# An eighth weight buffer, two waits of the matmul engine moved, and a rotation table made earlier, in a decoder layer on eight cores

## The chip, the cores and the metric

The kernel runs on the 8 cores of one Trainium2 chip, each with a matmul engine (PE, its weight loads shown as PEld), a vector engine (DVE), a scalar engine (ACT), a general engine (POOL), a queue engine (SP) and 16 DMA engines. The cores do not talk to each other: every core computes its own 64 of the 512 tokens and reads all weights itself. The metric is the device time of the slowest core in microseconds (us). Cores 0 to 3 are one die, cores 4 to 7 the other.

## The reference, cut to what matters

```python
u = rms_norm(x, norm_mix)
q, k, v, qi, ki, wi, s_in, g_a, g_b = split(u @ w_in)
y_a = sparse_attention(q, k, v, qi, ki, wi * scale, rel_bias)   # index scores, top 128 keys, softmax over them
y_b = s5_branch(s_in, ...)          # complex diagonal state space, scan over tokens, then a GLU
z = sigmoid(g_a) * (y_a @ w_branch_a) + sigmoid(g_b) * (y_b @ w_branch_b)
x = x + z @ w_out
x = x + cross_attention(rms_norm(x), rms_norm(mem), w_q, w_kv, w_o)
x = x + conv_ffn(rms_norm(x), w_up, conv_w, conv_b, w_down)     # width-3 convolution, silu(a) * b
return rms_norm(x, norm_final)
```

All is float32, SEQ 512, D_MODEL 2048, MEM_LEN 256, D_FF 5632. The weights are some 250 MB, and each core streams them through its on-chip memory once.

## The kernel before, in words

The weights are cut into 257 **units** of mostly 1024 KB (`STREAM`, lines 109 to 124), each one row block of one matrix. SP loads them one after the other in the order `LOADS`, into **places**: a ring of `RING` = 7 buffers of 2048 columns, and, later in the program, parts of other tensors that have become free (`open_slots`, lines 147 to 157: `x_area`, the end of `late`, five parts of `s_area`, two further parts, two of `x_area`). Before a load SP waits until PE has used up the unit that held the place before (L891), or, at the first use of a borrowed place, until the tensor is free (L892 to 903: the five parts of `s_area` wait for `gelu_done`). SP's queue is strictly in order: one load that has to wait holds all behind it.

PE goes through the stages s, (keys, q, q) eight times, (values, ga, ga) eight times, gb sixteen times, wa with the memory units m mixed in, glu, wb, wo with m, cq, co, up, down. A stage of 16 units makes 2048 output features for 66 tokens; a unit of q, ga, gb, wa, wb or wo is 32 narrow matmuls with their weight loads (`feature_unit`). Small **jobs** for the attention and the state-space branch stand between the units at places written by hand: `q_jobs`, `ga_jobs`, `gb_jobs` on PE, and lists that answer to them on ACT (`q_turns`, `ga_turns`) and straight code on DVE and POOL. The state-space branch is done in four quarters q = 0 to 3, each with these steps:

- `powers(q)` on POOL (6 operations of 128x512), then `s5_turn(q)` on PE (turns the powers, L466) and `s5_tables(q)` on ACT (copies them out), which lets POOL begin `powers(q+1)`.
- `s5_past(q)` on PE and ACT, `past(q)` on POOL: the state at the start of the own tokens.
- `s5_drive(q)` on PE and ACT: the inputs of the recurrence, into `bu`.
- `turns(q)`: the rotation table of the quarter (on DVE for 0 and 1, on POOL for 2 and 3). DVE uses `spin` for its two products.
- `unturn(q)`, `scan(q)`, `turn_back(q)` on DVE; the last one sets `states_ready`, on which `s5_out(q)` on PE (L500) waits.

Four buffers of their own are `relu` (two tiles of index scores, 1024 columns; used again for the squares of the memory tokens, a cross-attention query and one tap product of the convolution), `score` (512), `head_out` (256) and `mem_norm` (258), together 2050 columns, just above the 2048 of one ring place.

Of the kernel before, what the change touches and what calls it, by code (L numbers as in the profile page):

```python
# [27 lines left out]
AX_X = mybir.AxisListType.X  # L28
# [3 lines left out]
P = 128  # L32
D = 2048
T = 512
KD = D // P
M = 256
MT = M // P
# [53 lines left out]
RING = 7  # L91
# [83 lines left out]
def layer(nc, wstream, xt, memt, params, xrows, gfinal, b_re, b_im, c_re, c_im, rel, onehot, strips, out):  # L175
    ctx = ExitStack()
    with ctx:  # L177
        def sb(name, shape, dtype=F32):
            return ctx.enter_context(nc.sbuf_tensor(name, [P] + list(shape), dtype))
# [32 lines left out]
        relu = sb("relu", [2, T])  # L212
        score = sb("score", [T])
        head_out = sb("head_out", [2, P])
# [8 lines left out]
        bb_re, bb_im, cc, bbt, pw, pw_t, cs, bu, spin, s5t, lo, vsum, hi, xs = carve(s5_area, *shapes)  # L223
        ends = sb("ends", [2, SB, PRE])
# [38 lines left out]
        mem_norm = sb("mem_norm", [M + MT])  # L263
        mem_sum, mem_sq = mem_norm[:, 0:M], relu
# [5 lines left out]
        cq_f = relu[:, 0, 0:XH * WIN].rearrange("p (h t) -> p h t", h=XH)  # L270
# [5 lines left out]
        taps = [relu[:, :, :].rearrange("p a c -> p (a c)"), window[:, :, :].rearrange("p k t -> p (k t)"), newest]  # L276
# [91 lines left out]
        def _(pe):  # L368
# [97 lines left out]
            def s5_turn(q):  # L466
                def job():
                    pe.wait_ge(sem("powers_ready"), q + 1)
                    for n in range(2):
                        turn(f"powers{q}{n}", pw[:, n, :, :].rearrange("p j t -> p (j t)"), SB)  # L470
                return job
# [191 lines left out]
            q_jobs = {0: [turn_s], 1: [turn_b], 3: [s5_turn(0)], 4: [s5_past(0)], 5: [s5_drive(0)], 6: [s5_turn(1)], 10: [s5_past(1)],  # L663
# [32 lines left out]
            def more_places():  # L696
# [6 lines left out]
                       10: [turn_prob(4)], 11: [turn_prob(5), weigh(4), s5_out(2), s5_drive(3)], 12: [weigh(5)], 15: [s5_out(3)]}  # L703
# [27 lines left out]
            for k in range(HEADS):  # L731
                feature_unit("wa", k, lambda i: ya[:, i, :], wa_bank, wa_ready)
                if k >= 3 and k % 2 == 1:
                    memory_unit(M_WA + (k - 3) // 2)
# [181 lines left out]
        def _(dve):  # L916
# [262 lines left out]
            turn_back(0)  # L1179
            split_low(UNITS["values"][0])  # L1180
# [25 lines left out]
            def mem_squares(i):  # L1206
                dve.wait_ge(sem("mem_sq_done"), i + 1)
                sq = mem_sq[:, :, :].rearrange("p a b -> p (a b)").rearrange("p (k m) -> p m k", k=QUARTER)
                if i == 0:
                    nc.vector.reduce_sum(mem_sum, sq, AX_X).then_inc(sem("mem_sq_read"), 1)  # L1210
                else:
                    step(nc.vector.reduce_sum(score[:, M:2 * M], sq, AX_X))
                    plus(mem_sum, mem_sum, score[:, M:2 * M]).then_inc(sem("mem_sq_read"), 1)
                dve.wait_ge(sem("mem_sq_read"), i + 1)
# [9 lines left out]
            for s in range(SETS):  # L1224
                for r in range(G):
                    n = s * G + r
                    copied(dve, f"dots{s}{r}")
                    if r == 0:
                        ins = nc.vector.tensor_scalar(acc[:, s, :], relu[:, n % 2, :], widx[:, s, r:r + 1], None, ALU.mult)
                    else:  # L1230
                        ins = nc.vector.scalar_tensor_tensor(out=acc[:, s, :], in0=relu[:, n % 2, :], scalar=widx[:, s, r:r + 1],
                                                             in1=acc[:, s, :], op0=ALU.mult, op1=ALU.add)
                    ins.then_inc(sem("weighed"), 1)
                    dve.wait_ge(sem("weighed"), n + 1)
                    if n in (3, 8, 11):
                        split_low(UNITS["values"][2 + n // 5])
                    if n == 5:
                        turns(1)

# [116 lines left out]
            keep_y(2)  # L1356
            normalise(5)
            unturn(3)
            memory(0)
            scan(3)  # L1360
            turn_back(3)
            keep_y(3)
            gelu(0)
            split_memory(0)
# [144 lines left out]
        def _(act):  # L1509
# [96 lines left out]
            q_turns = {1: (turn_b, 0), 3: (s5_tables, 0), 4: (s5_past, 0), 5: (s5_drive, 0), 6: (s5_tables, 1), 10: (s5_past, 1),  # L1606
# [46 lines left out]
            def mem_square(i):  # L1653
                act.wait_ge(sem(f"mem_in{i}"), 16)
                if i:
                    act.wait_ge(sem("mem_sq_read"), i)
                else:
                    act.wait_ge(sem("weighed"), SETS * G)
                nc.scalar.activation(mem_sq[:, :, :].rearrange("p a b -> p (a b)"),
                                     mem_raw[:, i % 3, 1, :, :].rearrange("p k m -> p (k m)"), ACT.Square).then_inc(  # L1660
                    sem("mem_sq_done"), 1)
# [56 lines left out]
            memory(0)  # L1718
# [3 lines left out]
            act.dma_start(gfin, gfinal).then_inc(sem("gfin_in"), 16)  # L1722
            gelu(0)
            split_memory(0)
# [20 lines left out]
            for t in range(MT):  # L1745
                copy(vct[:, t, :], mv_bank[t][:, :], mem_norm[:, M + t:M + t + 1]).then_inc(sem("mem_values"), 1)

# [388 lines left out]
```

## Time and profile before

| what | value |
|---|---|
| time, median of 2 runs | 843.79 us (842.58 to 845.0) |
| time of the profiled execution | 845.22 us |
| its spans, slowest core 7 / fastest core 4 | 843.4 us / 834.8 us |
| PE busy on core 7 | 738.8 us (88%) |
| DMA | 257.06 MB, mean 305 GB/s |

The span is what the slowest core's instructions cover; the time has 1.8 us more around it. A busy PE is not a PE at its peak, since matmuls overlap and their ends are modelled. The row PEclk of the page is TensorE's granted clock in tenths, DMA the share of the 16 DMA engines' time in which they moved something. The kernel's stages lie in the span of core 7 like this: s until 57 us, keys and q until 139, values and ga until 210, gb until 280, wa to wo with the memory units until 412, cross attention until 458, up and down to the end.

### The profile page before, as it was taken

How to read it: one execution, taken by the hardware profiler on the slowest of the kernel's cores; microseconds unless marked ns; L12 is line 12 of the kernel's file. 1: busy time of each engine (PE TensorE's matmuls, PEld its weight loads, DVE VectorE, ACT ScalarE, POOL GpSimd, SP SyncE). 2: the span in 40 equal slices, each digit the busy share in tenths (PEclk: the TensorE clock that was granted, in tenths of full speed). 3: DMA queues.
4: the chain of work that ended last, by engine and by line, in shares of the span. 5: the costliest groups of instructions: out<-in, count | busy, mean ns of one | idle time of the engine just before them, and what ended most of it. 6: DMA issues, size and time to landing. Idle time of an engine off the chain costs nothing.

```text
span 843.4 us, 21348 instructions; the slowest of 8 cores (834.8 to 843.4 us)
## 1 busy us (share of the span) xinstructions
PE 738.8 (88%) x9820; PEld 492.1 (58%) x9820; DVE 290.8 (34%) x487; ACT 140.8 (17%) x244; POOL 204.7 (24%) x300
## 2 busy tenths in 40 slices
PE   6998999999899699999678999999998897665764
PEld 5877888688678699888666555555522242111111
DVE  7973236798535833621113121213030042000001
ACT  7821212312123213320111010000000001000000
POOL 0888878856050000000000012122121031000000
PEclk9998999999888688888998999999999999999999
DMA  8968788679999499999999999999999999999994
GB/s 255 318 170 251 232 263 278 227 239 317 321 338 314 144 324 333 320 336 325 331 341 337 328 327 345 341 333 327 339 340 336 326 339 340 340 322 341 342 336 174
DMA packets 42266, 257.06 MB, mean 305 GB/s; under 512 B 4832, under 2 KB 4832, under 8 KB 14400
## 3 DMA queue, kind: packets, MB, share of 16 engines
q1 hardware_dynamic: 40032, 250.85, 89.6%
q10 hardware_dynamic: 2144, 4.85, 2.4%
q8 instruction: 77, 1.26, 0.6%
q14 instruction: 13, 0.11, 0.1%
HBM read 254.37 MB, written 1.18 MB: 303 GB/s over the span
## 4 chain that ended last, share of the span: by engine, by line
PE 35%; DMA 28%; issue 1%; DVE 1%; ACT 0%; DVEq 0%; SPq 0%; ACTq 0%
PE bank L396 35%; DMA s_area<-wstream 16%; DMA keys_area<-wstream 8%; DMA ring<-wstream 4%; PE bank L432 0%; DVE s_rows L932 0%; DVE queries L1443 0%; DVE queries L936 0%; DVE late L1505 0%; DVE small L1432 0%; ACT queries L1798 0%; ACT acc L1759 0%; DVEq L177 0%; SPq L875 0%; DVE late L926 0%
## 5 line engine op out<-in xcount | busy, mean ns | idle before, releaser
L1813 POOL TENSOR_TENSOR relu<-queries,par 128x1024 f32<-128x1024 f32 (+1 forms) x6 | 16.2, 2702 | 415.6 <-DVE queries L936 415.6
L396 PE MATMUL bank<-ring,acc 128*32 128x512 f32 (+1 forms) x960 | 102.9, 551 | 6.2 <-DMA ring<-wstream 6.2
L1813 POOL TENSOR_TENSOR s_area<-s_area 128x512 f32<-128x512 f32 (+9 forms) x106 | 95.7, 903 | 27.8 <-ACT s_area L1518 20.1
L396 PEld LDWEIGHTS bank<-window,ring 128*64 128x64 f32 x2816 | 90.0, 143 | 19.5 <-issue 18.8
L396 PE MATMUL bank<-window,ring 128*64 128x66 f32 x2816 | 95.4, 229 | 3.5 <-issue 3.5
L396 PE MATMUL bank<-x_area_parts,ring_parts 128*128 128x256 f32 (+1 forms) x352 | 85.4, 358 | 0.0
L396 PEld LDWEIGHTS bank<-ring,acc 128*32 128x32 f32 x960 | 45.6, 110 | 56.0 <-issue 39.3
L396 PE MATMUL bank<-ring_parts,x_area_parts 128*128 128x512 f32 x224 | 69.6, 418 | 7.8 <-DVE late_parts L1025 7.8
L396 PE MATMUL bank<-s_area,acc 128*32 128x512 f32 (+1 forms) x720 | 73.7, 537 | 2.6 <-DMA s_area<-wstream 2.2
L961 DVE TENSOR_TENSOR ring_parts<-ring,ring_parts 128x1024 fp32r<-128x1024 f32 (+2 forms) x39 | 43.9, 1133 | 62.6 <-ACT ring_parts L1518 62.4
L396 PEld LDWEIGHTS bank<-x_area_parts,ring_parts 128*128 128x128 f32 x352 | 57.8, 208 | 11.0 <-issue 1.7
L1472 DVE TENSOR_SCALAR late<-bank,small 128x512 f32<-128x512 f32 (+1 forms) x6 | 4.2, 706 | 154.6 <-PE bank L396 154.6
L396 PEld LDWEIGHTS bank<-s_area,acc 128*32 128x32 f32 x720 | 32.6, 110 | 38.5 <-issue 26.8
L396 PEld LDWEIGHTS bank<-ring_parts,x_area_parts 128*128 128x128 f32 x224 | 44.5, 206 | 16.4 <-issue 8.0
L396 PE MATMUL bank<-ring,x_area 128*32 128x512 f32 x272 | 34.3, 624 | 20.5 <-DMA ring<-wstream 20.3
L1518 ACT ACTIVATE ring_parts<-ring 128x1024 fp32r<-128x1024 f32 (+2 forms) x41 | 36.4, 893 | 78.7 <-DMA ring<-wstream 78.7
L1418 DVE TENSOR_SCALAR small<-bank 128x3 f32<-128x3 f32 (+1 forms) x2 | 0.3, 161 | 136.5 <-PE bank L396 136.5
L1518 ACT ACTIVATE late<-bank,small 128x512 f32<-128x512 f32 (+1 forms) x12 | 7.8, 652 | 161.2 <-PE bank L396 161.2
L396 PEld LDWEIGHTS bank<-ring,x_area 128*32 128x32 f32 x272 | 7.3, 112 | 46.7 <-DMA ring<-wstream 33.7
L396 PE MATMUL bank<-s_area,x_area 128*32 128x512 f32 x192 | 23.1, 598 | 13.1 <-DMA s_area<-wstream 13.1
L396 PE MATMUL bank<-late_parts,ring_parts 128*128 128x512 f32 x80 | 32.2, 403 | 0.0
L396 PE MATMUL bank<-x_area,acc 128*32 128x512 f32 x264 | 30.8, 593 | 1.3 <-DMA x_area<-wstream 1.1
(270 smaller groups left out, 943.2 us busy)
## 6 DMA issues: line engine op xcount, KB each, us to landing
ring<-wstream SPq DMA_DIRECT2D x108, 1024.0 KB, 23.7
s_area<-wstream SPq DMA_DIRECT2D x52, 1024.0 KB, 31.9
late<-wstream SPq DMA_DIRECT2D x24, 1024.0 KB, 30.6
x_area<-wstream SPq DMA_DIRECT2D x22, 1024.0 KB, 31.9
ring<-wstream SPq DMA_DIRECT2D x23, 512.0 KB, 15.7
keys_area<-wstream SPq DMA_DIRECT2D x11, 1024.0 KB, 32.2
late<-xt SPq DMA_DIRECT2D x16, 256.0 KB, 15.8
ring<-wstream SPq DMA_DIRECT2D x8, 336.0 KB, 10.5
```

What stands on the lines that cost most here:

```text
L396: return nc.tensor.matmul(out_, lhs, rhs, start=start, stop=stop)
L961: nc.vector.tensor_tensor(low(u, n), slots[SLOT[u]][:, 0:n], high(u, n).bitcast(F32), ALU.subtract).then_inc(sem("w_lo"), 1)
L1418: read(nc.vector.tensor_scalar(v, b[:, 0:sums], 1.0 / D, EPS, ALU.mult, ALU.add), name)
L1472: nc.vector.tensor_scalar(rows[:, 1, 0:w], banks[1][:, 0:w], small[:, 93:94], None, ALU.mult).then_inc(sem("up_rows1"), 1)
L1518: return nc.scalar.activation(out_, in_, ACT.Copy, scale=scale)
L1813: return nc.gpsimd.tensor_tensor(out_, a, b, op)
```

## The change

- `RING` becomes 8. Room for it comes from the four buffers: `relu` now lies in `spin`, `score` in `xs` (the states that `turn_back` writes), `head_out` in `kit`, `mem_norm` in `norm`. The squares of the memory tokens and the cross-attention query go into `window`, one tap product into `s_rows`. The load of `gfinal` into `norm` goes to the end of ACT's memory part, behind a wait for `mem_keys` and `mem_values`.
- Since `spin` is now needed for the index scores, DVE makes the second rotation table, `turns(1)`, behind `turn_back(0)` and no longer between the index scores.
- In the q stage `s5_drive(0)` goes to unit 3, `s5_turn(0)` from unit 3 to 4, `s5_past(0)` from 4 to 5, `s5_turn(1)` from 6 to 7.
- At the end of gb, `s5_out(3)` goes behind the second wa unit; on DVE `unturn(3)` goes ahead of `normalise(5)`, and `memory(0)` with `split_memory(0)` behind `turn_back(3)`; on ACT `memory(0)` goes behind the gate's sigmoids, since `window` must have been used up by gb.

```diff
-RING = 7
+RING = 8
...
-        relu = sb("relu", [2, T])
-        score = sb("score", [T])
-        head_out = sb("head_out", [2, P])
...
+        relu = spin.rearrange("p n j t -> p (n j t)").rearrange("p (n t) -> p n t", n=2)
+        score = xs.rearrange("p n j t -> p (n j t)")[:, 0:T]
+        head_out = kit[:, 0:2 * P].rearrange("p (n t) -> p n t", n=2)
...
-        mem_norm = sb("mem_norm", [M + MT])
-        mem_sum, mem_sq = mem_norm[:, 0:M], relu
+        mem_norm = norm[:, 0:M + MT]
+        flat_window = window[:, :, :].rearrange("p k t -> p (k t)")
+        mem_sum, mem_sq = mem_norm[:, 0:M], flat_window[:, 0:QUARTER * M]
...
-            q_jobs = {0: [turn_s], 1: [turn_b], 3: [s5_turn(0)], 4: [s5_past(0)], 5: [s5_drive(0)], 6: [s5_turn(1)], 10: [s5_past(1)],
+            q_jobs = {0: [turn_s], 1: [turn_b], 3: [s5_drive(0)], 4: [s5_turn(0)], 5: [s5_past(0)], 7: [s5_turn(1)], 10: [s5_past(1)],
...
-                       10: [turn_prob(4)], 11: [turn_prob(5), weigh(4), s5_out(2), s5_drive(3)], 12: [weigh(5)], 15: [s5_out(3)]}
+                       10: [turn_prob(4)], 11: [turn_prob(5), weigh(4), s5_out(2), s5_drive(3)], 12: [weigh(5)]}
...
                 feature_unit("wa", k, lambda i: ya[:, i, :], wa_bank, wa_ready)
+                if k == 1:
+                    s5_out(3)()
                 if k >= 3 and k % 2 == 1:
...
             turn_back(0)
+            turns(1)
             split_low(UNITS["values"][0])
...
-                    if n == 5:
-                        turns(1)
...
             keep_y(2)
+            unturn(3)
             normalise(5)
-            unturn(3)
-            memory(0)
             scan(3)
             turn_back(3)
+            memory(0)
+            split_memory(0)
             keep_y(3)
             gelu(0)
-            split_memory(0)
             gelu(1)
...
-            q_turns = {1: (turn_b, 0), 3: (s5_tables, 0), 4: (s5_past, 0), 5: (s5_drive, 0), 6: (s5_tables, 1), 10: (s5_past, 1),
+            q_turns = {1: (turn_b, 0), 3: (s5_drive, 0), 4: (s5_tables, 0), 5: (s5_past, 0), 7: (s5_tables, 1), 10: (s5_past, 1),
...
-                    act.wait_ge(sem("weighed"), SETS * G)
+                    used(act, "gb")
...
             s5_drive(3)
-            memory(0)
             for j in range(len(PARTS)):
                 set_used(act, "gb", j)
                 nc.scalar.activation(part(sig_b, j), features_of(gb_bank, j), ACT.Sigmoid).then_inc(sem("gate_b_done"), 1)
-            act.dma_start(gfin, gfinal).then_inc(sem("gfin_in"), 16)
+            memory(0)
+            split_memory(0)
             gelu(0)
-            split_memory(0)
```

How instructions move on the engines is shown at three places. The line numbers of the changed kernel lie 1 to 4 higher.

**ACT in the q stage.** The first fence is before. `ring_parts` is a split of a keys unit, `128x512` from a bank with `s_area` as output is a drive or a table of powers (two copies each), `128x384` is a past.

```order
L1518 ACTIVATE s_area<-bank 128x512 x2
L1518 ACTIVATE ring_parts<-ring 128x672
L1615 DMA keys_area<-strips 128x1x512 x2
L1518 ACTIVATE s_area<-bank 128x512 x2
L1518 ACTIVATE s_area<-bank 128x384 x2
L1518 ACTIVATE ring_parts<-ring 128x672
L1518 ACTIVATE s_area<-bank 128x512 x4
L1518 ACTIVATE ring_parts<-ring 128x672 x2
L1518 ACTIVATE s_area<-bank 128x384 x2
```

And now:

```order
L1519 ACTIVATE s_area<-bank 128x512 x2
L1519 ACTIVATE ring_parts<-ring 128x672
L1616 DMA keys_area<-strips 128x1x512 x2
L1519 ACTIVATE s_area<-bank 128x512 x4
L1519 ACTIVATE ring_parts<-ring 128x672
L1519 ACTIVATE s_area<-bank 128x384 x2
L1519 ACTIVATE ring_parts<-ring 128x672
L1519 ACTIVATE s_area<-bank 128x512 x2
L1519 ACTIVATE ring_parts<-ring 128x672
L1519 ACTIVATE s_area<-bank 128x384 x2
```

The drive of quarter 0 now stands ahead of its powers (x4 is drive and powers), the past comes one split later, and the powers of quarter 1 one unit later.

**DVE behind the first turn back.** Before, from the last operations of `turn_back(0)` through `keep_keys`:

```order
L929 TENSOR_TENSOR s_area<-s_area 128x264
L1161 SCALAR_TENSOR_TENSOR s_area<-s_area 128x264
L961 TENSOR_TENSOR ring_parts<-ring,ring_parts 128x512
L926 TENSOR_TENSOR wi_t<-bank,norm 16x66
L926 TENSOR_TENSOR kit<-bank,norm 64x512
L1189 SCALAR_TENSOR_TENSOR keys_area<-bank,norm 128x512 x2
```

And now:

```order
L932 TENSOR_TENSOR s_area<-s_area 128x264
L1164 SCALAR_TENSOR_TENSOR s_area<-s_area 128x264
L929 TENSOR_TENSOR s_area<-s_area 128x512 x4
L932 TENSOR_TENSOR s_area<-s_area 128x512
L935 TENSOR_TENSOR s_area<-s_area 128x512
L964 TENSOR_TENSOR ring_parts<-ring,ring_parts 128x512
L929 TENSOR_TENSOR wi_t<-bank,norm 16x66
L929 TENSOR_TENSOR kit<-bank,norm 64x512
L1193 SCALAR_TENSOR_TENSOR keys_area<-bank,norm 128x512 x2
```

Six operations (x4 and two) stand ahead of the split of the first values unit and of the keys' copies. They are gone from between the index scores, where they stood 15 rows later.

**PE and DVE at the end of gb.** PE before (`window` is gb, the narrow `32x66` is `s5_out(3)`, `acc` is wa, the last row is the first memory unit):

```order
L396 MATMUL bank<-window,x_area 64x66 x32
L396 MATMUL bank<-window,late 64x66 x32
L396 MATMUL bank<-s_area 32x66 x8
L396 MATMUL bank<-acc,ring 64x66 x128
L396 MATMUL bank<-x_area_parts,ring_parts 128x256 x12
```

PE now:

```order
L397 MATMUL bank<-window,ring 64x66 x96
L397 MATMUL bank<-acc,x_area 64x66 x32
L397 MATMUL bank<-acc,late 64x66 x32
L397 MATMUL bank<-s_area 32x66 x8
L397 MATMUL bank<-acc,ring 64x66 x64
L397 MATMUL bank<-x_area_parts,ring_parts 128x256 x12
```

`s5_out(3)` stands two wa units later, still ahead of the memory unit. DVE before, from `keep_y(2)` to the scan of the last quarter:

```order
L932 TENSOR_TENSOR y<-bank,y_in 32x264
L1302 RECIPROCAL small<-small 128x1
L1305 TENSOR_SCALAR head_out<-bank,small 128x128
L936 STREAM_TRANSPOSE acc<-head_out 128x4x32
L926 TENSOR_TENSOR s_area<-s_area 128x512 x4
L932 TENSOR_TENSOR s_area<-s_area 128x512
L929 TENSOR_TENSOR s_area<-s_area 128x512
L1210 TENSOR_REDUCE mem_norm<-relu 128x256
L1220 SCALAR_TENSOR_TENSOR x_area_parts<-x_area,par,x_area_parts 128x256 x4
L1146 SCALAR_TENSOR_TENSOR s_area<-s5p,state,s_area 128x128 x8
```

DVE now:

```order
L935 TENSOR_TENSOR y<-bank,y_in 32x264
L929 TENSOR_TENSOR s_area<-s_area 128x512 x4
L935 TENSOR_TENSOR s_area<-s_area 128x512
L932 TENSOR_TENSOR s_area<-s_area 128x512
L1303 RECIPROCAL small<-small 128x1
L1306 TENSOR_SCALAR kit<-bank,small 128x128
L939 STREAM_TRANSPOSE acc<-kit 128x4x32
L1149 SCALAR_TENSOR_TENSOR s_area<-s5p,state,s_area 128x128 x8
```

The `unturn` goes ahead of the last head, and the memory's two rows go from ahead of the scan to behind `turn_back(3)`.

## Rows read from the trace of the kernel before

**Rows 1.** Spans and mean granted clock of cores.

```profile
core 0: 840.5 us, clock 0.974
core 7: 843.4 us, clock 0.942
```

**Rows 2.** Stretches of core 7: busy time by engine, clock, DMA share, GB/s.

```profile
75.00:100.00 25.00, 21.23 (x291) 18.34 (x288) 8.57 (x8) 4.79 (x8) 20.82 (x23) 0.86 0.74 230
150.00:175.00 25.00, 24.10 (x406) 15.79 (x406) 20.90 (x29) 6.96 (x13) 20.40 (x39) 1.00 0.63 216
250.00:275.00 25.00, 25.00 (x432) 21.99 (x430) 15.19 (x41) 8.44 (x15) 0.00 (x0) 0.81 0.95 315
275.00:300.00 25.00, 17.81 (x422) 17.41 (x417) 20.82 (x38) 7.31 (x12) 0.00 (x0) 0.68 0.56 175
300.00:350.00 50.00, 50.00 (x795) 45.76 (x795) 19.43 (x25) 13.55 (x22) 0.00 (x0) 0.81 0.99 323
700.00:800.00 100.00, 65.69 (x536) 14.84 (x528) 4.93 (x8) 2.85 (x5) 4.18 (x3) 0.98 1.00 337
```

**Rows 3.** Chain of waits of core 7: start, us, what.

```profile
587.96 33.83 DMA s_area<-wstream
802.76 32.01 DMA s_area<-wstream
```

**Rows 4.** SP's queue of core 7 in order of time: start, us, what.

```profile
277.71 0.33 SPq L875 DMA_DIRECT2D x_area<-wstream  x1
292.69 0.33 SPq L875 DMA_DIRECT2D ring<-wstream  x1
```

**Rows 5.** Landing times of loads into the borrowed places, issued from 297 to 397 us.

```profile
DMA to landing us min/median/max: 16.1/22.0/26.7
```

**Rows 6.** PE of core 7 in order of time, around the three places.

```profile
79.00 1.97 PE L432 MATMUL bank<-par,s_area 128*128 128x128 f32 x8 [3.77 <-POOL s_area L1813]
83.75 0.59 PE L396 MATMUL bank<-late_parts,ring_parts 128*128 128x512 f32 x1
84.65 0.39 PE L396 MATMUL bank<-late_parts,ring_parts 128*128 128x512 f32 x1
139.48 0.50 PE L396 MATMUL bank<-x_area_parts,ring_parts 128*128 128x512 f32 x1
277.49 2.37 PE L396 MATMUL bank<-window,late 128*64 128x66 f32 x64
287.05 1.97 PE L396 MATMUL bank<-s_area 128*32 128x66 f32 x16 [7.19 <-DVE s_area L1161]
```

**Rows 7.** POOL of core 7: the powers of quarter 0.

```profile
71.30 7.65 POOL L1813 TENSOR_TENSOR s_area<-s_area 128x512 f32<-128x512 f32 x6
```

**Rows 8.** DVE of core 7 in order of time: rotation tables, keys, last quarter.

```profile
121.54 4.72 DVE L926 TENSOR_TENSOR s_area<-s_area 128x512 f32<-128x512 f32 x4
136.50 0.68 DVE L926 TENSOR_TENSOR kit<-bank,norm 64x512 f32<-64x512 f32 x1
160.29 2.54 DVE L926 TENSOR_TENSOR s_area<-s_area 128x512 f32<-128x512 f32 x4
162.87 0.69 DVE L929 TENSOR_TENSOR s_area<-s_area 128x512 f32<-128x512 f32 x1
277.96 1.99 DVE L1210 TENSOR_REDUCE mem_norm<-relu 128x256 f32<-128x1024 f32 x1
281.58 3.11 DVE L1146 TENSOR_TENSOR_SCAN s_area<-s5p,state,s_area 128x128 f32<-128x128 f32 x8
```

**Rows 9.** ACT of core 7: the drive of quarter 3.

```profile
269.54 0.60 ACT L1518 ACTIVATE s_area<-bank 128x512 f32<-128x512 f32 x1 [0.47 <-PE bank L396]
```

**Rows 10.** DMA issues of the page: size in KB, median us to landing.

```profile
ring<-wstream SPq DMA_DIRECT2D x108, 1024.0 KB, 23.7
```

**Rows 11.** The same stretches as Rows 2, of core 0.

```profile
250.00:275.00 25.00, 22.61 (x454) 19.66 (x452) 17.31 (x45) 8.44 (x15) 0.00 (x0) 1.00 0.90 305
275.00:300.00 25.00, 17.57 (x440) 16.52 (x436) 19.02 (x35) 7.29 (x12) 0.00 (x0) 0.86 0.68 210
```

More of the change, by code:

```diff
@@ L269, in layer @@
         act_z, act_x = (a.rearrange("p s c -> p (s c)")[:, 0:KD * WIN].rearrange("p (k t) -> p k t", k=KD) for a in (acc[:, :, :], rows_x))
[L270 removed]
+        cq_f = flat_window[:, SETS * MT * P:SETS * MT * P + XH * WIN].rearrange("p (h t) -> p h t", h=XH)
         cross_chain = [acc[:, i, M + MT:M + MT + WIN] for i in range(SETS)]
@@ L275, in layer @@
         hidden, newest = carve(x_area[:, MEM_SLOTS * WIDE:], [FB, OWN], [2 * T])
-        taps = [relu[:, :, :].rearrange("p a c -> p (a c)"), window[:, :, :].rearrange("p k t -> p (k t)"), newest]
+        taps = [s_rows[:, :, :].rearrange("p a c -> p (a c)")[:, 0:2 * T], flat_window, newest]
         gate = kit
@@ L1207, in mem_squares @@
                 dve.wait_ge(sem("mem_sq_done"), i + 1)
-                sq = mem_sq[:, :, :].rearrange("p a b -> p (a b)").rearrange("p (k m) -> p m k", k=QUARTER)
+                sq = mem_sq.rearrange("p (k m) -> p m k", k=QUARTER)
                 if i == 0:
@@ L1211, in mem_squares @@
                 else:
-                    step(nc.vector.reduce_sum(score[:, M:2 * M], sq, AX_X))
-                    plus(mem_sum, mem_sum, score[:, M:2 * M]).then_inc(sem("mem_sq_read"), 1)
+                    step(nc.vector.reduce_sum(kit[:, 0:M], sq, AX_X))
+                    plus(mem_sum, mem_sum, kit[:, 0:M]).then_inc(sem("mem_sq_read"), 1)
                 dve.wait_ge(sem("mem_sq_read"), i + 1)
@@ L1657, in mem_square @@
                 else:
-                    act.wait_ge(sem("weighed"), SETS * G)
-                nc.scalar.activation(mem_sq[:, :, :].rearrange("p a b -> p (a b)"),
+                    used(act, "gb")
+                nc.scalar.activation(mem_sq,
                                      mem_raw[:, i % 3, 1, :, :].rearrange("p k m -> p (k m)"), ACT.Square).then_inc(
@@ L1746, in _ @@
                 copy(vct[:, t, :], mv_bank[t][:, :], mem_norm[:, M + t:M + t + 1]).then_inc(sem("mem_values"), 1)
+            act.wait_ge(sem("mem_keys"), XH)
+            act.wait_ge(sem("mem_values"), MT)
+            act.dma_start(gfin, gfinal).then_inc(sem("gfin_in"), 16)
             def row_squares(first):
```

## The prediction

> **What bounds the kernel now.** I read the spans first: the slowest core, 7, covers 843.4 us, core 0 of the other die 840.5 us [rows 1]. The profiled execution took 845.2 us, 1.4 us above the median of the two runs; I work against it and take the 1.4 off at the end. Then the stretches, for the DMA share [rows 2]: from 300 us on it is 0.99 to 1.00 at 323 to 337 GB/s, while PE's busy share falls to 66% at 700 to 800 us. The chain of waits agrees: its late pieces are loads that lie 32 to 34 us in the queue before they land, and the last one lands at 834.8 us (802.76 + 32.01) [rows 3], so 8.6 us of tail follow the last load. So the second half is a full DMA queue. A microsecond saved on PE after 300 us is worth nothing; only **idle DMA time before 300 us** is worth something, and the end moves with it one to one.
>
> There is much of it: the share is 0.74 at 75 to 100 us, 0.63 at 150 to 175, 0.56 at 275 to 300 [rows 2]. In these stages PE is the slower one, and SP stands in front of a full ring, since a load needs a place that PE has used up. The last hole is the plainest: SP issues at 277.71 us and then not until 292.69 us [rows 4]. In the middle of it PE does nothing for 7.19 us, waiting for DVE's `turn_back(3)` [rows 6]; the first place comes free when PE is through its first wa unit behind that wait.
>
> So the DMA's position at any time before 300 us is PE's position plus the places, and two things count: how early PE gets to the end of gb, and how many units lie ahead of it there.
>
> **Part by part.**
>
> *The eighth place.* A unit is 1024 KB [rows 10], 1.049 MB, at 337 GB/s [rows 2] 3.1 us. At the end of the last hole one unit more has landed: **-3.1 us**, once, however many holes there were. From 300 us on the places are not what holds the DMA: loads to borrowed places wait at least 16.1 us in the queue before they land [rows 5]. Below, 0 if the queue found something else to wait for; above, 3.1.
>
> *The wait for powers.* PE is through q unit 3 and waits 3.77 us for POOL's `powers(0)`, which end at 78.95 us (71.30 + 7.65) [rows 6, 7]. Now PE does `s5_drive(0)`, a keys unit and q unit 4 first. Those last over 8 us from 75.2 us, so the powers are ready some 4.6 us ahead. After the idle time one matmul takes 0.59 us at 83.75 and 0.39 again at 84.65 [rows 6], and the mean clock of that stretch is 0.86 [rows 2], which is 7 us at the lower level, 1.2 GHz. PE worked in 5.1 of them, 79.0 to 84.1, and did 2.5 us of work less. Together **-6.3 us**, with -3.8 as the near bound, if the clock falls anyway. The next POOL step starts some 3.5 us later (powers(1) at about 85.3 us), and the POOL chain behind it keeps its length. Its results still come before PE's new times: powers(1) at 93.8 against 96.5 us, which is the narrowest, 2.7 us.
>
> *The second rotation table.* Six DVE operations now stand ahead of the split of the first values unit and of `keep_keys`. The same six took 3.9 us between the index scores (2.54 + twice 0.69), and the four large ones of `unturn(0)`, beside POOL, 4.72, which makes 6.1 [rows 8]. POOL will be busy again, in the second half of its past: I take 4.5. PE's values unit began at 139.48 us [rows 6], the key copy that it waits for ended at 137.2 (136.50 + 0.68) [rows 8]: 2.3 us of slack. So PE newly waits **+2.2 us**, bounds +1.6 and +3.8, and a further 2 us if the clock falls after it. Gaps of that size stood on either side of that in this trace, so I leave the 2 us to the range. The 3.9 us that leave the index scores gain nothing: DVE is ahead of PE again by the end of the values.
>
> *DVE beside POOL.* The two engines slow each other here: four operations of one form took 2.54 us at one place, 4.72 at another [rows 8]. The Trainium skill (SBUF — State Buffer, the section on the two sides of the memory) has it that an operation of DVE with two inputs and one of GpSimd share a port under an exclusive lock, so that one blocks wholly while the other runs. By that rule the new wait would lie at the upper bound, 3.8 us, and the sum 1.6 us higher. The 4.72 for 2.54 agrees in direction; that POOL held the port then, these rows don't show.
>
> *The wait for states.* PE ends gb at 279.86 (277.49 + 2.37) and waits to 287.05 [rows 6]. Ahead of `turn_back(3)` DVE had waited for the last head and then done `memory(0)`, 1.99 and 1.67 us, from 277.96 on, ahead of the scan at 281.58 [rows 8]. Now the inputs are there at 270.1 us (269.54 + 0.60) [rows 9], unturn takes 4.0, the last head 1.0, the scan 3.1, turn back 2.3: states at about 280.5 us in the old times. PE asks two wa units later, at 284.4. The wait goes wholly, with near 4 us to spare. The memory's rows come behind: squares and splits until 286.4, then `gelu_done` near 289, while PE wants the first memory unit at 289 and SP wants `gelu_done` only after its queue has work to 293. Nothing new is late there by my count, but the margin on the memory unit is 2 to 3 us.
>
> What it is worth is not 7.19 us but the idle DMA time: 5% and 44% of two stretches of 25 us, 12.25 us [rows 2]. Walking SP's list with the new places: in the old times the loads behind the last gb units go out from 271.9 to 282.1 us with eight in the ring, two more go at once into the borrowed places, and the DMA lacks work for some 2 us only. So **-10.2 us**. Near bound -7.2, the bare wait; far bound -12.25.
>
> *What goes at nothing.* The shared buffers add no copy. `gfinal` is loaded later, but is first read in the last microseconds. `head_out` in `kit` and the memory's norm in `norm` change addresses only.
>
> **Sum.** -3.1 - 6.3 + 2.2 - 10.2 = -17.4 us on core 7: 845.2 to 827.8, and 826.4 with the 1.4 us off. Core 0 has 840.5 us now and a smaller hole, 2.5 + 8.0 = 10.5 us [rows 11], so with a shorter wait for powers, -2.4 for its first two parts, 840.5 - 8.5 - 3.1 - 2.4 gives a span of 826.5 beside core 7's 826.0. The spans come closer together, since the slow cores have the large holes, so I take core 7's number: **826 us**, 2.1% less than 843.8.
>
> **The rivals.**
>
> *The hole closes in part.* The DMA catches up with PE already within gb, and a new wait of some microseconds takes the old one's place: the memory unit for its splits, or SP for `gelu_done`. For it: only 2 to 3 us of margin, and DMA shares of 0.90 to 0.95 ahead of the hole [rows 2, 11]. Against: the ACT and DVE rows concerned add up to no more. Half of the hole's 10.2 us stays: 831.
>
> *The early gain is lost.* The table makes PE wait 3.8 us and the clock falls after it, 2.5 more, so powers and table come to zero: -3.1 - 10.2 from 843.8, hence 830. With both this and the one above, 835.
>
> *The wait stays.* `turn_back(3)` is late all the same, because DVE is held before `unturn(3)` in some way that I don't see: ring and powers alone, -7.2: 837.
>
> *Slower, by PE's clock.* Core 7 runs at a granted 0.81 at 250 to 275 us and at 300 to 350 [rows 2], between its levels, and without an idle time ahead of the first. A PE that waits less may be cut earlier. If it were 0.81 from the start of the keys (61 us) to the end of gb, some 200 us of work that is now at 2.4 GHz would take 23% longer, +46 us, and nothing hides it while the ring is the limit: 826 + 46 = 872. It decides from 17.4 / 0.23 = 75 us of such work on; below that the change still gains. Against: the stretch 150 to 175 shows 1.00, though it is the one where PE has least idle. The Trainium skill (TensorE: Matmul & The Clock Gate, the warning on the peak-current limiter) says that a whole die is held at 13/16 once three of its cores run dense matmuls. Here the mean clocks of cores 0 and 7 are 0.974 and 0.942 [rows 1], and 13/16 is the 0.81 of core 7. By the rule such a cut is to be expected as the cores get denser.
>
> **How the numbers follow.** The forecast 0.62 (its own range 819 to 832, from the bounds of table, powers and hole), the hole in part 0.13, the early gain lost 0.10, the wait that stays 0.09, the clock 0.06, of which 0.02 is a shorter cut between 837 and 860. The range that leaves out 2 in 10 reaches from 818 to 837. What a measurement of this kernel can tell from no change is about 2%, so the bound is 826.9 us, just above my forecast: faster by over 2% is somewhat more than 0.6 of the forecast's 0.62, 0.40; slower by over 2% the long cut alone, 0.04; within 2% the rest, 0.56.
>
> **What would show it.** Powers: PE without a wait near 79 us, clock 1.00 there. Table: a wait of PE of about 2 us ahead of the first values unit, near 133 us, put down to DVE. States: no wait of over 1 us between gb and wa, and the stretch around 275 to 300 with a DMA share of over 0.9. Ring: the last load lands, and the idle DMA time before 350 us falls, by 17 us. Wrong would be: holes of the same size at other places, a clock of 0.81 before 240 us, or a DMA share under 0.97 behind 300 us, which would mean that PE had become the bound there.

## The result and the profile after

The changed kernel took **831.85 us** (median of 11 runs; 844.24 for 10 of the kernel before beside them). The ratio is 0.986, with a 95% interval of 0.9807 to 0.9913: 1.4% less, hence within 2%. Forecast were 826 us and a range of 818 to 837. So the range held the time, and the gain was 12 us in place of 18. In some executions of either kernel cores of one die ran longer at a lower clock; the medians take them in, the ratios and their intervals leave them out.

The profiled execution took 830.15 us. First the spans and clocks by core:

```profile
core 0: 826.3 us, clock 0.972
...
core 4: 826.1 us, clock 0.983
...
core 6: 828.4 us, clock 0.950
core 7: 825.9 us, clock 0.953
```

Core 7 went from 843.4 [rows 1] to 825.9, core 6 is the slowest now, and core 4, the fastest before at 834.8, gained least. The mean of the eight spans fell by 14.0 us. Now the stretches of core 6 (busy time by engine, clock, DMA share, GB/s):

```profile
75.00:100.00 25.00, 25.00 (x405) 21.90 (x400) 8.38 (x9) 6.38 (x11) 17.92 (x19) 1.00 0.94 306
125.00:150.00 25.00, 21.04 (x378) 17.65 (x377) 17.17 (x32) 4.45 (x11) 21.74 (x44) 0.93 0.62 209
150.00:175.00 25.00, 24.63 (x442) 16.89 (x441) 17.50 (x25) 6.87 (x13) 20.54 (x41) 1.00 0.71 239
250.00:275.00 25.00, 24.14 (x519) 21.32 (x517) 20.55 (x53) 6.50 (x12) 0.00 (x0) 1.00 0.92 301
275.00:300.00 25.00, 20.22 (x434) 18.81 (x431) 14.83 (x24) 10.09 (x17) 0.00 (x0) 0.81 0.93 315
300.00:350.00 50.00, 49.55 (x742) 45.25 (x742) 25.78 (x33) 16.15 (x24) 0.00 (x0) 0.81 0.95 320
```

Against [rows 2], two of the three poor stretches are filled: 75 to 100 us has a share of 0.94 at full clock, in place of 0.74 at 0.86, and 275 to 300 us has 0.93 in place of 0.56. But 125 to 150 us is a new hole, with a share of 0.62. The kernel before had 0.88 there on this core, at full clock:

```profile
125.00:150.00 25.00, 25.00 (x516) 21.55 (x516) 15.05 (x30) 5.88 (x12) 21.74 (x44) 1.00 0.88 275
```

PE of the changed kernel in order of time shows what stands in it (start, length, the wait ahead in brackets):

```profile
134.06 1.97 PE L397 MATMUL bank<-s_area 128*32 128x66 f32 x16 [2.93 <-DVE s_area L1164]
...
139.54 0.47 PE L397 MATMUL bank<-x_area_parts,ring_parts 128*128 128x512 f32 x1 [1.03 <-DVE kit L929]
```

The first is `s5_out(0)`, which waits 2.93 us for `turn_back(0)`; its matmuls then take 1.97 us, where they took 1.11 in the kernel before, since the granted clock had gone to its lower level. The second is the first values unit, which waits for the key copy. It begins at 139.54 us; in the kernel before it began at 139.48 [rows 6]. **PE came to the states 5.1 us earlier than before (131.1 us against 136.2), and has nothing left of that at 139.5.**

How far ahead the DMA is can be counted directly: for each core, the time at which its packets had moved so many MB, and how much earlier that is than in the kernel before (mean of the cores, us). Differences in this table carry most of what follows. The kernel before reached the marks at 121, 159, 259 and 301 us.

| kernel | 30 MB | 40 MB | 70 MB | 80 MB |
|---|---|---|---|---|
| changed kernel | 8.1 | 3.4 | 4.0 | 14.4 |
| the same once more (e9) | 8.5 | 3.0 | 3.8 | 14.6 |
| powers part undone (e1) | 3.4 | 2.1 | 2.8 | 13.3 |
| eighth place undone (e2) | 5.3 | -0.6 | 0.2 | 10.3 |
| states part undone (e3) | 8.3 | 3.0 | 3.9 | 6.6 |
| unturn early (e4) | 7.8 | 4.1 | 4.9 | 15.5 |
| table late (e5) | 8.8 | 5.2 | 6.2 | 16.6 |
| both (e6; again, e10) | 8.5; 8.8 | 8.2; 8.3 | 8.2; 8.3 | 19.3; 18.8 |
| before + powers + states (e7) | 5.5 | 2.0 | 1.4 | 11.6 |
| quiet GpSimd (e8) | 8.6 | 6.0 | 6.7 | 16.6 |
| both, powers undone (e11) | 3.9 | 3.7 | 4.6 | 15.6 |

The first row tells the story: 8.1 us ahead at 30 MB, 4.7 of them lost by 40 MB, 10.4 won at the end of gb (70 to 80 MB). At 254 MB it is 14.1, so hardly anything changes behind the 80th MB. Of the other kernels, which did not run beside that execution of the kernel before, all gain 1.3 to 3.5 us more over the following 520 us of full queue, the unaltered kernel of e9 too (17.1 at 254 MB). So I compare parts at 80 MB. Of the two kernels that ran twice, the rows differ by at most 0.5 us.

### The profile page after: what moved, and what is told of

It reads as the page before. It is cut to its first block, busy times and chain, and to the rows that moved or that the text cites. A ratio compares the mean times of both kernels' runs of the same rounds, so it can differ in the third digit from the quotient of the medians.

```text
span 828.4 us, 21350 instructions; the slowest of 8 cores (822.5 to 828.4 us)
## 1 busy us (share of the span) xinstructions
PE 728.4 (88%) x9820; PEld 499.2 (60%) x9820; DVE 291.5 (35%) x487; ACT 140.3 (17%) x244; POOL 204.7 (25%) x300
## 4 chain that ended last, share of the span: by engine, by line
PE 70%; DMA 21%; issue 4%; DVE 3%; ACT 1%; DVEq 0%; SPq 0%; ACTq 0%
PE bank L397 69%; DMA ring<-wstream 9%; DMA late<-wstream 5%; DMA s_area<-wstream 4%; DMA x_area<-wstream 4%; DVE s_area L929 1%; PE bank L433 1%; DVE s_area L1149 1%; DVE s_area L932 0%; DVE acc L1235 0%; ACT ring_parts L1519 0%; DVE queries L1444 0%; DVE queries L939 0%; DVE late_parts L1028 0%; DVE late L1506 0%
## 5 line engine op out<-in xcount | busy, mean ns | idle before, releaser
L1816 POOL TENSOR_TENSOR s_rows<-queries,par 128x1024 f32<-128x1024 f32 (+1 forms) x6 | 16.2, 2702 | 399.1 <-DVE queries L939 399.1
L397 PE MATMUL bank<-ring,acc 128*32 128x512 f32 (+1 forms) x1056 | 110.9, 544 | 3.2 <-DMA ring<-wstream 3.0
L397 PEld LDWEIGHTS bank<-window,ring 128*64 128x64 f32 x2944 | 92.1, 141 | 21.5 <-issue 21.0
L397 PE MATMUL bank<-window,ring 128*64 128x66 f32 x2944 | 97.5, 227 | 6.1 <-issue 6.0
L397 PEld LDWEIGHTS bank<-ring,acc 128*32 128x32 f32 x1056 | 55.7, 110 | 48.9 <-issue 41.2
L397 PE MATMUL bank<-s_area,acc 128*32 128x512 f32 (+1 forms) x576 | 66.3, 575 | 0.0
L397 PE MATMUL bank<-ring,x_area 128*32 128x512 f32 x304 | 36.5, 598 | 20.9 <-DMA ring<-wstream 20.9
L397 PE MATMUL bank<-s_area,x_area 128*32 128x512 f32 x208 | 25.0, 598 | 14.8 <-DMA s_area<-wstream 14.8
```

Of the source, the lines that this page charges most:

```text
L397: return nc.tensor.matmul(out_, lhs, rhs, start=start, stop=stop)
L1816: return nc.gpsimd.tensor_tensor(out_, a, b, op)
```

## The experiments

Two questions: what each part is worth, and what took the early lead back. **Theory A:** DVE's chain (unturn, scan, turn back of quarter 0) is the next limit behind the powers, and got only little earlier. **Theory B:** the second table, now ahead of the key copy, is the cost. A look at DVE says where to search. The kernel before, core 6, then the changed one, at `unturn(0)`:

```profile
121.33 4.72 DVE L926 TENSOR_TENSOR s_area<-s_area 128x512 f32<-128x512 f32 x4
126.09 0.69 DVE L932 TENSOR_TENSOR s_area<-s_area 128x512 f32<-128x512 f32 x1
126.70 0.71 DVE L929 TENSOR_TENSOR s_area<-s_area 128x512 f32<-128x512 f32 x1
...
134.98 0.43 DVE L1161 SCALAR_TENSOR_TENSOR s_area<-s_area 128x264 f32<-128x264 f32 x1
```

```profile
116.64 6.12 DVE L929 TENSOR_TENSOR s_area<-s_area 128x512 f32<-128x512 f32 x4
122.79 1.38 DVE L935 TENSOR_TENSOR s_area<-s_area 128x512 f32<-128x512 f32 x1
124.09 1.49 DVE L932 TENSOR_TENSOR s_area<-s_area 128x512 f32<-128x512 f32 x1
125.62 5.55 DVE L1149 TENSOR_TENSOR_SCAN s_area<-s5p,state,s_area 128x128 f32<-128x128 f32 x8
...
133.57 0.43 DVE L1164 SCALAR_TENSOR_TENSOR s_area<-s_area 128x264 f32<-128x264 f32 x1
133.92 2.49 DVE L929 TENSOR_TENSOR s_area<-s_area 128x512 f32<-128x512 f32 x4
...
138.75 0.68 DVE L929 TENSOR_TENSOR kit<-bank,norm 64x512 f32<-64x512 f32 x1
```

`unturn(0)` begins 4.7 us earlier, but takes 9.0 us in place of 6.1, and `turn_back(0)` 0.5 us more, so the states come at 134.0 instead of 135.4: 1.4 us earlier. In the kernel before PE asked for them at 136.21 us, 0.8 us behind them (0.8 on every core). So PE could come 2.2 us earlier and came 5.1: the difference is the wait of 2.9 us. PE of core 6, before:

```profile
136.21 1.11 PE L396 MATMUL bank<-s_area 128*32 128x66 f32 x16
```

**e1, powers undone.**

```diff
-q_jobs = {... 3: [s5_drive(0)], 4: [s5_turn(0)], 5: [s5_past(0)], 7: [s5_turn(1)], ...
+q_jobs = {... 3: [s5_turn(0)], 4: [s5_past(0)], 5: [s5_drive(0)], 6: [s5_turn(1)], ...
```
(and the same in ACT's list)

> The changed kernel with the PE jobs behind the q units in the old order (powers asked for ahead of the drive of quarter 0); ring place, second table and states part stay. Theory A: the gain of the powers part is real up to 120 us but is taken back at the first turn back, because DVE's chain (unturn, scan, turn back of quarter 0) is the next limit and got only 1.4 us earlier. Then undoing the powers brings the 3.8 us wait near 79 us back, but the 2.9 us wait near 134 us and the lower clock behind it go, and the time rises by only 1 to 2 us over the changed kernel. Theory B: the parts add as in the sum, the wait at 134 us belongs to the second table alone and stays: the time rises by 6.3 us (3.8 at least).

827.82 us, ratio 0.9832 (0.9783 to 0.988), which can't be told from the changed kernel. The wait of 3 to 4.5 us near 79 us is back; the one at 134 is gone, and the first values unit waits 1.60 us. At 30 MB the lead is 4.7 us smaller, at 80 MB 1.1. **Theory A** holds: the part is worth 4.7 us where it acts, and all but 1.1 is taken back at the first turn back.

**e2, the place undone.**

```diff
-RING = 8
+RING = 7
```

> The changed kernel with seven ring places in place of eight, nothing else. Theory A: the place is worth one unit of 1.049 MB, 3.1 us of the DMA's time at the end of the last stretch in which PE holds the ring: 3.1 us slower than the changed kernel. Theory B: since the hole at the end of gb has closed, the queue is hardly short of places there and the borrowed places feed it: under 1 us slower.

At 30 MB 2.8, at 80 MB 4.1 us less lead. The time is no help, as the runs scatter (ratio 0.9873, 0.9809 to 0.9938). The place is worth its unit, 3.1 us, and perhaps a little more.

**e3, states undone.**

```diff
-            unturn(3)
-            normalise(5)
-            scan(3)
-            turn_back(3)
-            memory(0)
+            normalise(5)
+            unturn(3)
+            memory(0)
+            scan(3)
+            turn_back(3)
```
(and `s5_out(3)` back behind gb unit 15; on ACT only `gelu(0)` and `split_memory(0)` change places again, while `memory(0)` stays behind the gate's sigmoids)

> The changed kernel with only the states part undone: the output of quarter 3 again behind the last gb unit, DVE and ACT in their old order around it. Theory A: the hole in the DMA's work between 275 and 300 us comes back whole, about 10 us of it: 10 us slower than the changed kernel, with a PE wait of 7 us or more near 284 us. Theory B: the earlier arrival of everything lets the inputs of quarter 3 come earlier as well, so that the wait is shorter than before: 5 to 7 us slower.

835.28 us, ratio 0.9948 (0.9914 to 0.9982). At 80 MB 7.8 us less lead. PE of core 6:

```profile
286.36 1.97 PE L397 MATMUL bank<-s_area 128*32 128x66 f32 x16 [10.49 <-DVE s_area L1162]
```

The wait is 10.5 us on every core, longer than the 7.19 of before [rows 6]. But this edit does not bring back the old order whole. The squares of the memory still go into `window`, so ACT makes them only behind gb, and DVE, whose `memory(0)` is ahead of the scan again, waits for them (core 6, DVE, then ACT):

```profile
277.36 1.91 DVE L1212 TENSOR_REDUCE norm<-window 128x256 f32<-128x1024 f32 x1 [5.11 <-ACT window L1658]
```

```profile
276.21 1.05 ACT L1658 ACTIVATE window<-x_area 128x1024 f32<-128x1024 f32 x1
```

DVE waits 4.1 to 5.5 us there, by core, and under 0.1 us in the kernel before. Its `unturn(3)` was done at 272.2 us, 5.6 us earlier than before on this core and 2.6 in the mean, as theory B had it. So the 7.8 us are the price of the states part and of this new wait together. Without the wait, by an estimate that takes all of it off (4.7 us, mean of the cores), the states part would be worth 3.1 us at least; where it lies between 3.1 and 7.8 no run shows. From 70 to 80 MB this kernel still gains 2.7 us on the one before, against 10.4 with the states part.

**e4, unturn early.** DVE is idle ahead of each split of a keys unit, and with the changed order the inputs of quarter 0 lie ready from 80 us on.

```diff
-            for u in range(4, KD // 2):
+            for u in range(4, 6):
                 split_low(UNITS["keys"][u])
             unturn(0)
+            split_low(UNITS["keys"][6])
             scan(0)
+            split_low(UNITS["keys"][7])
             turn_back(0)
```

> The changed kernel with DVE's unturn of quarter 0 moved ahead of the split of keys unit 6, and its scan ahead of the split of keys unit 7. Theory A: the loss between 121 and 160 us (4.5 us of the lead, mean of the cores) is DVE's late chain: the states of quarter 0 then come at 123 to 126 us instead of 134, PE does not wait near 134 us, its clock stays at 1.00 from 125 to 150 us, the first values unit begins 4 to 6 us earlier, and the end comes 4 to 5 us earlier than in the changed kernel, 0.980 of the kernel before. Theory B: the second table ahead of the key copy is the cost in itself; then the wait moves to the first values unit and keeps 2 to 3 us of its length, and the end gains under 2 us. Theory C: DVE beside POOL's past of quarter 0 gets so slow that the splits of keys units 6 and 7 come late and PE waits near 115 us: no gain.

828.6 us, ratio 0.9807 (0.9743 to 0.9871), at 80 MB only 1.1 us more lead. The wait at 134 us is gone, but (core 6, PE, then DVE):

```profile
138.26 0.47 PE L397 MATMUL bank<-x_area_parts,ring_parts 128*128 128x512 f32 x1 [1.96 <-DVE kit L929]
```

```profile
115.67 9.56 DVE L1149 TENSOR_TENSOR_SCAN s_area<-s5p,state,s_area 128x128 f32<-128x128 f32 x8 [8.56 <-POOL state L1818]
```

Here **Theory B** was right: the wait moved to the key copy behind the table. (A wait of 1.97 us stands there on every core.) And my time for the states (123 to 126 us) was missed: the scan had to wait for GpSimd's past until 115.6 us, and then took 9.56 us in place of 5.55, so they came at 130.5. Neither theory alone explains the loss.

**e5, the table late**, with unturn where the changed kernel has it; **e6, both moves.**

```diff
             turn_back(0)
-            turns(1)
...
             keep_keys()
             keep_y(0)
+            turns(1)
```

> The changed kernel with the second rotation table made on DVE behind the key copies and the first y, not ahead of them; unturn of quarter 0 stays where it is. In the run with the early unturn the PE wait had moved from 134 us to a wait of 1.97 us at 138.3 us for the key copy, behind 6.1 us of the table. Theory A (table and late states each hold the PE in turn, and the one that is left decides): the wait of 2.9 us near 134 us stays, the key copy comes about 3.8 us earlier, so that the first values unit begins at 136 to 137 us instead of 139.5, and the lead at 40 MB grows by about 3 us. Theory B (only the late states matter, since PE waited there longest): the first values unit begins at 139 us as before, no gain.

> Both DVE moves together: unturn of quarter 0 ahead of the split of keys unit 6, its scan ahead of that of unit 7, and the second table behind the key copies. Theory A: no wait of PE over 1 us between 100 and 150 us, the first values unit at 136 to 137 us with the clock at 1.00, the lead of the DMA at 40 MB 3 to 4 us larger than in the changed kernel, and the end 3 to 4 us earlier, a ratio to the kernel before of 0.977 to 0.981. Theory B: what DVE gains it gives back beside GpSimd, whose past of quarter 0 ended at 115.6 us in place of 112.5 and which made the scan 9.6 us instead of 5.6; then a wait of 2 us or more stands at 130 to 140 us again and the gain stays at the 1 us of the early unturn alone.

e5: 825.57 us, ratio 0.9838 (0.9815 to 0.9861), at 80 MB 2.2 us more lead, 1.8 at 40 MB. The wait of 2.63 us at 133.7 stays, and the one for the key copy is gone. On core 6 the first values unit begins at 138.26 us and not at 136 to 137: the clock fell behind the wait, and the unit ahead of it took 3.58 us in place of 2.09. The 1.8 us are less than the 3 expected, and nothing like theory B's zero.

e6: **822.18 us, ratio 0.9796 (0.9776 to 0.9815)**, 4.9 us more lead at 80 MB. The first values unit begins at 134.87 us, earlier than expected, without a wait; the stretch of core 6:

```profile
125.00:150.00 25.00, 24.55 (x452) 19.83 (x454) 16.48 (x27) 5.80 (x12) 21.90 (x42) 1.00 0.80 254
```

Clock 1.00 and a share of 0.80 for 0.93 and 0.62. The two moves bring 1.1 and 2.2 us alone and 4.9 together: they stand one behind the other on the same path, and PE takes whichever is later.

**e7, the table at its old place**: the kernel before, seven places and own buffers, with the powers and states parts. It differs from e2 by the table's place and the buffers.

```diff
-            turn_back(0)
-            turns(1)
+            turn_back(0)
...
+                    if n == 5:
+                        turns(1)
```

> The kernel before with the powers part and the states part alone: seven places, relu in a buffer of its own, and the second rotation table at its old place among the index scores. It differs from the changed kernel without its eighth place (lead of 0.6 us lost at 40 MB, 10.3 us won at 80 MB) by the place of the table alone. Theory A: the table ahead of the key copies costs 3 us: the first values unit begins at 136 to 137 us, and the lead at 40 and at 80 MB is 3 us larger than without the place. Theory B: the wait at 134 us decides and the table is free: the same within 1 us.

830.0 us, ratio 0.9892 (0.9869 to 0.9916). Against e2 the lead is 2.6 us larger at 40 MB, but 1.2 at 70 and 1.3 at 80. So the table's new place costs 2.6 us and gives back half. Among the index scores it seems to have held PE too: e7 has a wait of 1.0 to 2.2 us there on six cores (core 6 below), the changed kernel none over 0.9.

```profile
164.89 1.09 PE L396 MATMUL bank<-kit,queries 64*32 64x512 f32 x16 [2.16 <-ACT relu L1637]
```

**e8, quiet GpSimd.** The edit, on GpSimd:

```diff
-            powers(2)
-            past(1)
+            copied(pool, "powers10")
+            copied(pool, "powers11")
+            tt(pw[:, 1, :, :], pw[:, 1, :, :], pw[:, 0, :, :], ALU.mult).then_inc(sem("powers_ready"), 1)
+            pool.wait_ge(sem("powers_ready"), 3)
+            pool.wait_ge(sem("state_step"), 12)
+            past(1)
```

> The changed kernel in which GpSimd leaves out five of the six operations of the powers of quarter 2 (those states' output is then not the reference's) and waits with its past of quarter 1 until DVE is through unturn(0). Only the neighbour of DVE's unturn changes. Theory A: unturn(0) took 9.0 us in the changed kernel since GpSimd's 128x512 operations ran beside it; now it takes 4.0 to 4.5 us (four of 0.65 and two of 0.69), the states of quarter 0 come 4 to 5 us earlier and PE's wait near 134 us is gone. Theory B: DVE is slow there for another reason (PE's or the DMA's traffic in the same buffers): it takes 8 to 9 us again.

GpSimd leaves out five of the six operations of `powers(2)` here, so the time is not one of the whole layer. DVE of core 6:

```profile
115.38 2.61 DVE L929 TENSOR_TENSOR s_area<-s_area 128x512 f32<-128x512 f32 x4
118.03 0.69 DVE L935 TENSOR_TENSOR s_area<-s_area 128x512 f32<-128x512 f32 x1
118.64 0.68 DVE L932 TENSOR_TENSOR s_area<-s_area 128x512 f32<-128x512 f32 x1
```

828.73 us in one run. Unturn takes 4.0 us in place of 9.0, with the neighbour alone changed: this is shown. The wait at 134 us is gone, one of 2.15 us for the key copy remains, as in e4. In the changed kernel GpSimd was still at the powers of quarter 2 when unturn began, since they start 2.1 us later than before and unturn 4.7 us earlier (first row); in the one before it had finished them (second):

```profile
112.46 8.34 POOL L1816 TENSOR_TENSOR s_area<-s_area 128x512 f32<-128x512 f32 x6
```

```profile
110.36 7.89 POOL L1813 TENSOR_TENSOR s_area<-s_area 128x512 f32<-128x512 f32 x6
```

The means of these rows hide who pays. Single operations of the changed kernel, GpSimd, then DVE:

```profile
119.19 1.61 POOL L1816 TENSOR_TENSOR s_area<-s_area 128x512 f32<-128x512 f32 x1
120.87 1.33 POOL L1816 TENSOR_TENSOR s_area<-s_area 128x384 f32<-128x384 f32 x1
```

```profile
119.69 1.65 DVE L929 TENSOR_TENSOR s_area<-s_area 128x512 f32<-128x512 f32 x1
```

And two of the kernel before, GpSimd with DVE idle, then DVE beside a 128x384 operation:

```profile
115.83 1.06 POOL L1813 TENSOR_TENSOR s_area<-s_area 128x512 f32<-128x512 f32 x1
```

```profile
122.75 1.50 DVE L926 TENSOR_TENSOR s_area<-s_area 128x512 f32<-128x512 f32 x1
```

Three of unturn's six operations now run beside 128x512 operations and three beside the past's 128x384 ones, and each takes 1.38 to 1.65 us in place of 0.65. In the kernel before only the first two ran beside 128x384 ones, at 1.50 us each, and the other four beside narrow ones, at 0.69 to 0.97. So the width of the neighbour counts little between 384 and 512; what counts is how many wide ones lie beside. GpSimd pays too: three of its 128x512 operations took 1.56, 1.39 and 1.61 us, where the same three took 1.06, 1.06 and 1.27 before, alone. The Trainium skill (SBUF — State Buffer, SBUF: two separate sides) has the shared port as a lock that is held for a whole operation, with the other engine blocked. These rows agree that the two take turns, one operation of each in about 1.5 us; but that is less than the 1.71 us of 0.65 and 1.06 one after the other.

**e9, e10, e11.** The changed kernel and e6 once more on one chip, and e6 with the powers part undone (the diff of e1).

> The changed kernel once more, unaltered, beside its corrected form on one chip, so that the two are compared directly. Its lead over the kernel before at 80 MB was 14.4 us. Theory A: 14 to 15 us again, with the wait of 2.9 us near 134 us and unturn(0) at 9.0 us. Theory B: the runs since then were made under other conditions, and it now leads by as much as the corrected form.

> The kernel with both DVE moves once more, beside the changed kernel on one chip. Theory A: 4 to 5 us faster than the changed kernel, from a first values unit at 136 us in place of 139.5. Theory B: no difference beyond 1 us on the same chip.

> Both DVE moves with the powers part undone. In the changed kernel undoing it cost only 1.1 us at 80 MB, though it was 4.7 us at 30 MB. Theory A: the powers part lost its worth to DVE's late chain alone; with the chain early it is worth what it brings near 79 us, so that undoing it now costs 4 to 6 us at 80 MB. Theory B: the worth goes somewhere else on the way (the ring's places, later waits), and undoing it costs 1 to 2 us here too.

e9: 828.48 us, ratio 0.9854 (0.9817 to 0.9891), a lead of 14.6 us at 80 MB, the wait near 134 us on every core (2.1 to 2.9 us) and unturn at 8.9 us. e10: 822.84 us, ratio 0.9791 (0.9761 to 0.9822). The two ratios differ by 0.6%, some 5 us, and their intervals just touch; at 80 MB e10 leads by 4.2 us more. e6 and e10 are the version that beats both kernels. e11: 828.52 us, ratio 0.9876 (0.9829 to 0.9922), and at 40 MB 4.6, at 80 MB 3.2 to 3.7 us less lead than e10 and e6. So the powers part, worth 1.1 us in the changed kernel, is worth 3 to 4 once DVE's chain is early, a little less than the 4 to 6 expected. So most of its gain had gone at the first turn back; about 1 us of the 4.6 at 40 MB still gets lost by 80 MB, and where is open.

## Why the prediction came out as it did

The direction was right. The forecast gain of 2.1% is more than the interval of the ratio allows (0.9 to 1.9%): the sum was 17.4 us where the mean of the cores shows 14.4 at 80 MB. By its terms:

- **The eighth place, -3.1.** Measured 2.8 at 30 and 4.1 at 80 MB. Right within 1 us.
- **The wait for powers, -6.3 (near bound 3.8).** Gone as described, with clock 1.00. It brought 4.7 us at 30 MB, between the bounds. This is the term that failed, not there but at 134 us: 1.1 us net in the changed kernel. The sentence "the POOL chain behind it keeps its length. Its results still come before PE's new times" checked one result, powers(1), and called it the narrowest with 2.7 us. The states of quarter 0, which had 0.8 us, do not appear in it. Their chain on DVE did begin earlier with PE, by 4.7 of 5.1 us, and that alone would have left no wait. But it grew by 2.9 us in unturn and 0.5 in turn back, because the two shifts that the prediction names, GpSimd later and PE earlier, brought GpSimd's wide operations beside it; e8 shows it for unturn.
- **The second table, +2.2.** Measured 2.6 at 40 MB and 1.3 at 80. The expected length, 4.5 us, was 3.9 (2.49 + twice 0.7): GpSimd was at its small operations. "The 3.9 us that leave the index scores gain nothing" was wrong by some 1.3 us.
- **The clock behind a new wait** was left to the range at 2 us. It did fall: on core 6 the matmuls of `s5_out(0)` took 1.97 us instead of 1.11.
- **The hole at the end of gb, -10.2.** 10.4 us from 70 to 80 MB; idle DMA time from 250 to 300 us went from 11.4 to 1.7 us (mean of the cores). Right in size. How much of it is the states part is not shown: e3 says 7.7 at most, and that holds a wait of some 4.7 us that neither kernel has ahead of its last scan.
- **"A microsecond saved on PE after 300 us is worth nothing."** True of six cores, for which the share of 300 to 350 us is 0.99 and more. On the two that ran at 0.81 it was not; core 7, then core 0:

```profile
300.00:350.00 50.00, 50.00 (x743) 45.59 (x743) 25.62 (x33) 15.93 (x24) 0.00 (x0) 0.81 0.91 304
```

```profile
300.00:350.00 50.00, 47.56 (x816) 42.74 (x812) 25.61 (x33) 16.28 (x25) 0.00 (x0) 1.00 1.00 337
```

  Core 7 lost 4.7 us of DMA time there, core 6 2.2 us, and core 6 is the slowest. In e6, where no core was at 0.81, all eight have 0.99 and more. This is the sign that the prediction had named, a share under 0.97: closing the hole used up the slack that PE at the lower clock had had. The last load of core 6 lands at 819.65 us, 8.75 us before the end, as in [rows 3]:

```profile
787.32 32.34 DMA x_area<-wstream
```

Of the rivals, **the early gain lost** (830 us) is what happened: by it powers and table come to nothing, through a longer wait and a fallen clock, and the place and the hole alone count. The kernel of e2 holds just these two parts ahead of the hole, and it led by -0.6 us at 40 MB and 0.2 at 70; what is left of the 14.4 is the place (4.1) and the hole (10.1 from 70 to 80 MB). It had a chance of 0.10. It put the wait down to the table alone, where the runs show two causes in a row. The hole did not stay in part, and no core ran at 0.81 ahead of the end of gb.

Two of the signs came otherwise than named. The wait of 2 us ahead of the first values unit came as 2.93 us for the states and 1.03 us for the key copy. And the idle DMA time before 350 us (the part of the 16 engines' time without a packet) fell not by 17 us but by 9.8, from 50.8 to 41.0 (mean of the cores). Up to the mark of 80 MB it fell by 11.0 us, where the lead is 14.4: the other 3.4 us are packets that took less time for the same bytes. So the end did not move with the idle time "one to one", and the cause of the rest is open. The prediction's own range of 819 to 832 does not follow from its bounds either: with the place at 3.1 us they give 823.8 to 833.5.

Core 7 alone went down by 17.5 us, the forecast to a tenth. That is no proof of the steps: at 70 MB it led by 4.6 us where my terms make 7.2, and it won 13.7 us at the hole.

The time missed the forecast by 5.5 us (831.85 against 826.4), and only 2.4 of that is in the profiled executions (830.15 against 827.8). The other 3.1 us lie in how executions scatter: 831.85 is 1.7 us above its profiled execution, where the sum took 1.4 off. The unaltered kernel of e9 had a profiled execution of 827.71 us, so near the forecast's 827.8 by luck.

## What to carry to other kernels

When a wait is removed, list every later handoff to the engine that now comes earlier, with its slack in the trace before (here 0.8 us), not only the handoffs that belong to the moved step. The gain can be that slack and what the producer's chain itself moves, here 0.8 and 1.4 us of 5.1. A chain that begins earlier need not end earlier by as much, since a neighbour whose work shifts can stretch it. When a part is undone to price it, look for waits that neither kernel had: a buffer that moved with another part can hold the old order back, as `window` did in e3. Two late things that stand one behind the other on one path hide each other, so test them together as well as singly.

## What was not expected of the hardware

- DVE operations of 128x512 with two inputs in the buffers took 0.65 us alone, and 1.38 to 1.65 beside GpSimd's of 128x384 or 128x512, which themselves went from 1.06 to 1.39 us and more. A scan of 128x128 took 0.39 us alone (eight in 3.11 [rows 8]) and 1.16 to 1.45 beside the wide ones in e4, where GpSimd's of 128x512 took 1.06 to 1.29, as they do alone.
- The level of 0.81 came in pairs of cores and changed from run to run: cores 6 and 7 in the changed kernel, 0 and 1 in the same kernel run again, 6 and 7 in e10, none at all in e2, e3 and e6. It began between 242 and 436 us and ended some 160 us later, with short breaks; in e8 cores 6 and 7 had it twice, from 290 and from 671 us. The Trainium skill (TensorE: Matmul & The Clock Gate, the warning on the peak-current limiter) has a whole die at this level while three of its cores run dense matmuls. So it was in e5 and e8 (cores 4 to 7). In e7 the same four cores had it as two pairs, from 293 and from 432 us, and in the other runs one pair of a die at most, though the eight cores did the same work in all.
- A PE wait of 1.97 us at 138 us in e4, the same on all cores, was followed by the lower clock on five of them (matmuls of 0.63 us for 0.39) and not on three; one of 1.60 us at 141 us in e1 on none.
- PE stalls of 2.3 to 4 us, for which the profile names no releaser, stand near 283 us on every core of the changed kernel, and others of 1.7 to 4.4 us near 213 us in both kernels. At 283 us the DMA queue was nearly full, a share of 0.93 and more, and they cost little. Their cause was not tried.
